# Window scores ahead of the transposes in each step of the prompt attention

## The chip, the cores and the metric

The kernel runs on 1 core of one Trainium2 chip. The metric is the device time in microseconds (us). Engines are named as in the profile: PE is TensorE (matmuls and transposes), PEld its weight loads, DVE VectorE, ACT ScalarE, POOL GpSimd, SP the engine that issues most DMAs. The engines run their own programs side by side and wait for each other by semaphores.

## The reference: what is computed

One step of a one-layer decoder for a prompt of 1024 tokens and for 8 decoded tokens: projections, retention, sparse attention with three branches (compressed, selected, window), the output projection and the MLP. The part that matters here is the prompt attention of two branches (heads of 64, 8 query heads in 2 groups of 4, blocks of 128 queries; the compressed branch has 16 keys a group):

```python
def sel_attend(q, kg, vg, pos_q, tok, ok):
    s = jnp.einsum('...qgrd,...qgskd->...qgrsk', q, kg).astype(jnp.float32) * SCALE
    ...
    p = jax.nn.softmax(s.reshape(s.shape[:-2] + (-1,)), axis=-1).reshape(s.shape)
    return jnp.einsum('...qgrsk,...qgskd->...qgrd', p.astype(vg.dtype), vg)

def window_attend(q, k, v, pos_q, pos_k):
    s = jnp.einsum('...qgrd,...kgd->...qgrk', q, k).astype(jnp.float32) * SCALE
    ...
    p = jax.nn.softmax(s, axis=-1)
    return jnp.einsum('...qgrk,...kgd->...qgrd', p.astype(v.dtype), v)

def nsa_combine(gates, o_cmp, o_sel, o_win):
    o = gates[..., 0:1] * o_cmp + gates[..., 1:2] * o_sel + gates[..., 2:3] * o_win
```

With 1024 tokens every earlier block is selected, so the selected branch of a query block i looks at key blocks 0 to i, and the window branch at the last five of them (four whole ones' worth of positions).

## The kernel before, in words

The program has four stages with a barrier of all engines between them: projection, the caches and the decoded tokens, the prompt attention (`stage_attend`), and the tail (output projection and MLP). The change lies in the third, on TensorE alone.

`stage_attend` makes 64 **steps**. A step k is one query block i (128 queries; they go from i = 7 down to 0, here called row blocks 7 to 0, eight steps each), one group g of two and one head r of four in it. The work of a step is spread over several turns of each engine's loop:

- **TensorE** makes the selected scores of step k (`sel_keys`, into banks 0 and 1 of the PSUM memory: two products for each stretch of up to 512 keys, since the keys are split in a high and a low part, and one that adds the causal mask; lines 1575 to 1587 and 1604). It makes the window scores (`other_keys`, banks 2 and 3; the same lines, with 1626 or 1629 for the mask); for r = 0 the scores of the compressed branch for all four heads follow them (`group_blocks`, lines 1611 and 1613). It transposes the probabilities of step k-2 (`turn`, line 1642, in groups of four blocks that go to banks 4 and 5 in turn; for the last head also line 1650, the compressed ones). And it makes a quarter of the products of the values with the probabilities of the group before (`output`, lines 1667 and 1671).
- **VectorE** takes the maximum of the selected scores (line 1790), scales the probabilities of step k-1 (1797 to 1804), for r = 0 also those of the compressed branch (1760 to 1768), then takes the maximum of the window scores (1816; for r = 0 also 1751 and 1753). For the third head it adds the halves of a finished group (1776, 1779). Once a row block, in its fourth step, it makes the low part of the next queries (1739); in step 21 it does so for the first tile of the output weights.
- **ScalarE** first copies the transposes of step k-2 out of PSUM (1707, and 1712 for the compressed ones), then makes the exponential of the selected scores of step k (1721) and that of the window scores (1727). A reading of the accumulator follows each exponential, and the semaphore `exps` counts both. For r = 0 the exponential of the compressed branch comes after (1730). Once a row block it makes the high part of the next queries (1692).

What may start when: the selected scores of k wait for the selected exponential of k-1, since it reads the banks that they overwrite; the window scores wait in the same way for the window exponential of k-1. The transposes of k-2 wait for VectorE's scaling of that step, and each group of them from the third on for ScalarE's copy of the one two before. The selected exponential of k stands in ScalarE's program behind the copies of the transposes of k-2. There are three buffers of probabilities.

The order on TensorE is written out by hand, in the loop at line 1675: selected scores of k, transposes of k-2, window scores of k, products with the values.

Of the kernel before, what the change touches and what calls it, by code (L numbers as in the profile page):

```python
# [1498 lines left out]
def stage_attend(nc, m, ps, io):  # L1499
# [10 lines left out]
    with Stage(nc, "att") as ctx:  # L1510
# [21 lines left out]
        steps = [(i, g, r) for i in ORDER for g in range(G) for r in range(R)]  # L1532
# [37 lines left out]
        def _(pe):  # L1570
# [104 lines left out]
            for k in range(len(steps) + 6):  # L1675
                if k < len(steps):
                    sel_keys(k)
                if 2 <= k < len(steps) + 2:
                    turn(k - 2)
                if k < len(steps):  # L1680
                    other_keys(k)

                if k >= R + 2:
                    output((k - 2) // R - 1, (k - 2) % R)

# [737 lines left out]
```

## Time and profile before

| what | us |
|---|---|
| median of 3 runs | 1821.07 (1820.65 to 1822.03) |
| the profiled execution | 1817.28 |
| its span | 1815.5 |
| attention stage, on TensorE | about 643 to 939 |
| TensorE busy in that stretch | 272.89 |
| VectorE busy in it | 218.76 |
| ScalarE busy in it | 190.25 |

The span runs from the first to the last instruction of the profiled execution. Busy times of an engine are added up in the stretch; those of TensorE overlap a little, since its matmuls are pipelined. In a timeline a row gives the start, the duration, and in brackets how long the engine had been idle before it and what it had waited for.

### The profile page before, as it was taken

Reading aid. Unit: us, or ns where it says so; the run is one execution under the profiler, and the core shown is the slowest. Engines: PE = TensorE matmul, PEld = TensorE weight load, DVE = VectorE, ACT = ScalarE, POOL = GpSimd, SP = SyncE. Lnnn points to the kernel's source line nnn. Section 1 sums busy time; section 2 is a strip of 40 time slices with the busy share of each in tenths; the row PEclk is TensorE's granted clock in tenths of the full one; section 3 lists DMA queues with packets and bytes.
Section 4 is the critical chain, followed back from the end, with each engine's and each line's share of the span. In section 5 each row is a group of like instructions: output and inputs, shape, how many; then the busy total and the mean of one; then the engine's idle time right before and its main releaser. Section 6 shows DMA issues by size and latency. Waiting matters only on the chain. (4 is left out here: it accounts for less than half of the span.)

```text
span 1815.5 us, 29532 instructions
## 1 busy us (share of the span) xinstructions
PE 1701.9 (94%) x11632; PEld 1513.5 (83%) x11632; DVE 838.9 (46%) x1607; ACT 617.1 (34%) x1189; POOL 148.8 (8%) x261
## 2 busy tenths in 40 slices
PE   5999999995999779999989999999999999999997
PEld 4989988994874655555559889999999999999997
DVE  5556342131116366777866674322332233223476
ACT  5222322210010156666646554202320232023343
POOL 1000000013534300000000110000000000000011
PEclk9999999997999799999999999999999999999999
DMA  8111011144966500000026633211111111111465
GB/s 293 47 48 48 24 48 42 47 105 113 239 186 193 153 15 1 1 1 1 1 76 188 171 118 89 58 47 48 47 47 47 47 47 47 47 47 47 116 175 164
DMA packets 215500, 148.98 MB, mean 82 GB/s; under 512 B 13565, under 2 KB 204882, under 8 KB 214978
## 3 DMA queue, kind: packets, MB, share of 16 engines
q1 hardware_dynamic: 180050, 99.38, 19.5%
q0 software_dynamic: 12848, 37.47, 6.7%
q10 hardware_dynamic: 22464, 10.23, 2.2%
q8 instruction: 93, 1.52, 0.4%
q14 instruction: 45, 0.37, 0.1%
HBM read 134.76 MB, written 16.47 MB: 83 GB/s over the span
## 5 line engine op out<-in xcount | busy, mean ns | idle before, releaser
L2120 PE MATMUL psum<-act_hi,whi 128*128 128x344 f32 x952 | 306.7, 322 | 5.3 <-issue 5.3
L2120 PE MATMUL psum<-act_hi,wlo 128*128 128x344 f32 x952 | 304.0, 319 | 0.0
L2120 PE MATMUL psum<-act_lo,whi 128*128 128x344 f32 x952 | 304.0, 319 | 0.0
L2237 DVE TENSOR_TENSOR wlo<-wraw,whi 128x1024 fp32r<-128x1024 f32 x111 | 136.0, 1225 | 255.4 <-ACT whi L2135 255.2
L2120 PE MATMUL psum<-hidden_hi,whi 128*128 128x344 f32 x768 | 246.4, 321 | 0.0
L2120 PE MATMUL psum<-hidden_hi,wlo 128*128 128x344 f32 x768 | 245.3, 319 | 0.0
L2120 PE MATMUL psum<-hidden_lo,whi 128*128 128x344 f32 x768 | 245.2, 319 | 0.0
L2135 ACT ACTIVATE whi<-wraw 128x1024 fp32r<-128x1024 f32 x111 | 117.4, 1057 | 339.7 <-PE psum L2120 327.6
L235 PE MATMUL psum<-act_hi,whi 128*128 128x344 f32 x648 | 214.0, 330 | 4.0 <-DVE act_lo L408 4.0
L235 PE MATMUL psum<-act_hi,wlo 128*128 128x344 f32 x648 | 207.6, 320 | 0.0
L235 PE MATMUL psum<-act_lo,whi 128*128 128x344 f32 x648 | 207.4, 320 | 0.0
L2120 PEld LDWEIGHTS psum<-act_hi,whi 128*128 128x128 f32 x952 | 178.9, 188 | 8.1 <-issue 6.8
L2120 PEld LDWEIGHTS psum<-act_hi,wlo 128*128 128x128 f32 x952 | 178.9, 188 | 0.0
L2120 PEld LDWEIGHTS psum<-act_lo,whi 128*128 128x128 f32 x952 | 178.8, 188 | 0.1
L2120 PEld LDWEIGHTS psum<-hidden_hi,whi 128*128 128x128 f32 x768 | 144.3, 188 | 0.2
L2120 PEld LDWEIGHTS psum<-hidden_lo,whi 128*128 128x128 f32 x768 | 144.2, 188 | 0.2
L2120 PEld LDWEIGHTS psum<-hidden_hi,wlo 128*128 128x128 f32 x768 | 144.3, 188 | 0.0
L235 PEld LDWEIGHTS psum<-act_hi,whi 128*128 128x128 f32 x648 | 122.4, 189 | 11.4 <-DVE act_lo L408 4.5
L235 PEld LDWEIGHTS psum<-act_lo,whi 128*128 128x128 f32 x648 | 122.4, 189 | 0.4
L235 PEld LDWEIGHTS psum<-act_hi,wlo 128*128 128x128 f32 x648 | 122.3, 189 | 0.0
L2156 ACT ACTIVATE relu_squared<-relu 128x344 f32<-128x344 f32 x96 | 47.3, 493 | 160.4 <-DVE relu L2263 160.4
L2273 DVE TENSOR_TENSOR hidden_lo<-relu_squared,hidden_hi 128x344 fp32r<-128x344 f32 x96 | 49.6, 517 | 98.5 <-ACT hidden_hi L2160 98.5
(389 smaller groups left out, 2475.4 us busy)
## 6 DMA issues: line engine op xcount, KB each, us to landing
wraw<-in_w_down SPq DMA_DIRECT2D x48, 512.0 KB, 3.6
wraw<-in_w_up SPq DMA_DIRECT2D x40, 512.0 KB, 4.0
wraw<-in_w_in SPq DMA_DIRECT2D x27, 512.0 KB, 3.8
wraw<-in_w_o SPq DMA_DIRECT2D x23, 512.0 KB, 3.8
h_features<-mixed_then_h POOLq DMA_DIRECT2D x24, 172.0 KB, 2.4
h_again<-h_features POOLq DMA_DIRECT2D x24, 172.0 KB, 2.8
x_rows<-in_x_prompt SPq DMA_DIRECT2D x4, 1024.0 KB, 9.1
dec_pages<-in_cache_sel_k SPq DMA_DIRECT2D x64, 64.0 KB, 3.2
```

The costliest lines, as they stand in the source:

```text
L235: last = pe.matmul(out, w[:, kt, :], x[:, kt, :], start=(kt == 0 and n == 0), stop=(kt == KT - 1 and n == 2))
L2120: last = pe.matmul(ps[:, u % 3, 0:TN], wt[:, kt, :], xt[:, kt, cols], start=(kt == 0 and i == 0), stop=(kt == KT - 1 and i == 2))
L2135: act.activation(m.whi[p % 2][:], wraw[raw_slot[p]][:], ACT.Copy).then_inc(hi_ready, 1)
L2156: act.activation(f[k % 3][:], r[k % 3][:], ACT.Square).then_inc(f_squared, 1)
L2237: dve.tensor_tensor(m.wlo[p % 2][:], wraw[raw_slot[p]][:], m.whi[p % 2][:].bitcast(F32), ALU.subtract).then_inc(lo_ready, 1)
L2273: dve.tensor_tensor(flo[:, n, chunk(c)], f[k % 3][:], fhi[:, n, chunk(c)].bitcast(F32), ALU.subtract).then_inc(f_lo, 1)
```

## The change

The window scores of step k move up in TensorE's loop: they now stand directly behind the selected scores of the same step, and the transposes of step k-2 come behind both. The products with the values stay last. Their waits move with them: the wait for the window exponential of step k-1 now stands ahead of the transposes. No other engine's program changes.

```diff
@@ -1675,11 +1675,9 @@
             for k in range(len(steps) + 6):
                 if k < len(steps):
                     sel_keys(k)
+                    other_keys(k)
                 if 2 <= k < len(steps) + 2:
                     turn(k - 2)
-                if k < len(steps):
-                    other_keys(k)
-
                 if k >= R + 2:
                     output((k - 2) // R - 1, (k - 2) % R)
```

TensorE's order before, in row block 3 at the first head of its second group (step 36). `sel_kT` and `win_kT` are the keys of the two branches, `att_p` the probabilities, `const` the identity for the transposes, `window_edges_bf` the masks, `cmp_kT_prompt` the compressed keys, `att_pT` the transposed probabilities; the last row is a part of the products with the values.

```order
2627 L1578 MATMUL psum<-sel_kT_hi,att_q_split_85 128x512
2628 L1578 MATMUL psum<-sel_kT_lo,att_q_split_85 128x512
2629 L1604 MATMUL psum<-window_edges_bf,ident_bf 128x128
2630 L1642 MATMUL psum<-const,att_p_9519 128x128 x8
2631 L1578 MATMUL psum<-win_kT_hi,att_q_split_85 128x512
2632 L1578 MATMUL psum<-win_kT_lo,att_q_split_85 128x512
2633 L1629 MATMUL psum<-window_edges_bf,ident_bf 128x128
2634 L1611 MATMUL psum<-cmp_kT_prompt,att_q_split_85 128x40 x4
2635 L1613 MATMUL psum<-att_cmp_bias,ident_bf 128x160
2636 L1671 MATMUL psum<-att_pT_9528,win_v_rows 64x512 x2
```

The same step on TensorE in the changed kernel:

```order
2627 L1578 MATMUL psum<-sel_kT_hi,att_q_split_85 128x512
2628 L1578 MATMUL psum<-sel_kT_lo,att_q_split_85 128x512
2629 L1604 MATMUL psum<-window_edges_bf,ident_bf 128x128
2630 L1578 MATMUL psum<-win_kT_hi,att_q_split_85 128x512
2631 L1578 MATMUL psum<-win_kT_lo,att_q_split_85 128x512
2632 L1629 MATMUL psum<-window_edges_bf,ident_bf 128x128
2633 L1611 MATMUL psum<-cmp_kT_prompt,att_q_split_85 128x40 x4
2634 L1613 MATMUL psum<-att_cmp_bias,ident_bf 128x160
2635 L1642 MATMUL psum<-const,att_p_9519 128x128 x8
2636 L1671 MATMUL psum<-att_pT_9528,win_v_rows 64x512 x2
```

The eight transposes moved from the place behind the selected scores to the place behind the five rows of the window scores and the compressed ones. In a step with another head than the first, the rows of lines 1611 and 1613 are not there, and the transposes move past three rows; the step after this one is such a step, and has the four compressed transposes (line 1650) as well. Before:

```order
2637 L1578 MATMUL psum<-sel_kT_hi,att_q_split_85 128x512
2638 L1578 MATMUL psum<-sel_kT_lo,att_q_split_85 128x512
2639 L1604 MATMUL psum<-window_edges_bf,ident_bf 128x128
2640 L1642 MATMUL psum<-const,att_p_9520 128x128 x8
2641 L1650 MATMUL psum<-const,att_p_cmp_9521 40x128 x4
2642 L1578 MATMUL psum<-win_kT_hi,att_q_split_85 128x512
```

And the same place of TensorE's program in the changed kernel:

```order
2637 L1578 MATMUL psum<-sel_kT_hi,att_q_split_85 128x512
2638 L1578 MATMUL psum<-sel_kT_lo,att_q_split_85 128x512
2639 L1604 MATMUL psum<-window_edges_bf,ident_bf 128x128
2640 L1578 MATMUL psum<-win_kT_hi,att_q_split_85 128x512
2641 L1578 MATMUL psum<-win_kT_lo,att_q_split_85 128x512
2642 L1629 MATMUL psum<-window_edges_bf,ident_bf 128x128
2643 L1642 MATMUL psum<-const,att_p_9520 128x128 x8
```

Both groups of transposes, of lines 1642 and 1650, now stand behind the window scores.

## Rows read from the trace of the kernel before

**Rows 1.** The page's first part: busy time of TensorE over the span.
```profile
PE 1701.9 (94%) x11632; PEld 1513.5 (83%) x11632; DVE 838.9 (46%) x1607; ACT 617.1 (34%) x1189; POOL 148.8 (8%) x261
```

**Rows 2.** Stretches: from:to, length, busy us of each engine, granted clock.
```profile
652.00:662.00 10.00, 6.80 (x30) 5.44 (x30) 5.20 (x9) 5.97 (x12) 0.00 (x0) 0.67 0.00 0
662.00:692.00 30.00, 25.72 (x159) 18.03 (x158) 21.88 (x43) 21.58 (x47) 0.00 (x0) 1.00 0.00 1
825.00:858.00 33.00, 32.66 (x181) 17.82 (x179) 26.03 (x68) 22.40 (x54) 0.00 (x0) 1.00 0.00 1
913.00:939.00 26.00, 23.48 (x119) 11.74 (x118) 18.35 (x72) 12.41 (x47) 0.00 (x0) 1.00 0.00 1
643.00:939.00 296.00, 272.89 (x1544) 166.45 (x1544) 218.76 (x542) 190.25 (x455) 0.00 (x0) 0.99 0.01 3
```

**Rows 3.** Waits from 692 to 939: total us, times, longest us.
```profile
ACT att_p L1727 <- DVE att_columns L1816: 24.2, 36, 1.8
ACT att_p L1727 <- DVE att_p_cmp L1753: 22.5, 14, 2.0
...
PE psum L1642 <- ACT att_pT L1707: 7.4, 25, 0.8
```

**Rows 4.** Timeline of TensorE in row block 7: start, duration, engine.
```profile
655.77 0.47 PE L1642 MATMUL psum<-const,att_p 128*128 128x128 f32 x1 [2.64 <-ACT att_pT L1707]
...
658.97 0.80 PE L1578 MATMUL psum<-sel_kT_hi,att_q_split 128*128 128x512 f32 x1 [0.57 <-ACT att_p L1721]
...
665.32 0.50 PE L1578 MATMUL psum<-sel_kT_hi,att_q_split 128*128 128x512 f32 x1 [1.01 <-ACT att_p L1721]
...
670.33 0.51 PE L1578 MATMUL psum<-sel_kT_hi,att_q_split 128*128 128x512 f32 x1 [0.19 <-ACT att_p L1721]
```

**Rows 5.** Timeline of row block 6, step 10, TensorE and then ScalarE.
```profile
700.53 0.51 PE L1578 MATMUL psum<-sel_kT_hi,att_q_split 128*128 128x512 f32 x1
...
703.22 0.42 PE L1585 MATMUL psum<-win_kT_hi,att_q_split 128*128 128x384 f32 x1
...
704.10 1.07 PE L1667 MATMUL psum<-att_p_cmpT,cmp_v_prompt 40*64 40x512 f32 x2
...
706.10 0.50 PE L1578 MATMUL psum<-sel_kT_hi,att_q_split 128*128 128x512 f32 x1
...
705.03 0.19 ACT L1721 ACTIVATION_READ_ACCUMULATOR att_p<-psum,att_columns 128x1 f32 x1
```

**Rows 6.** Timeline of row block 3, step 36, TensorE and then ScalarE.
```profile
840.38 0.50 PE L1578 MATMUL psum<-sel_kT_hi,att_q_split 128*128 128x512 f32 x1
...
841.02 1.04 PE L1642 MATMUL psum<-const,att_p 128*128 128x128 f32 x8
841.98 0.50 PE L1578 MATMUL psum<-win_kT_hi,att_q_split 128*128 128x512 f32 x1
...
843.65 1.08 PE L1671 MATMUL psum<-att_pT,win_v_rows 128*64 128x512 f32 x4
844.66 0.50 PE L1578 MATMUL psum<-sel_kT_hi,att_q_split 128*128 128x512 f32 x1
...
841.74 0.19 ACT L1727 ACTIVATION_READ_ACCUMULATOR att_p<-psum,att_columns 128x1 f32 x1
...
843.35 0.22 ACT L1721 ACTIVATION_READ_ACCUMULATOR att_p<-psum,att_columns 128x1 f32 x1
```

**Rows 7.** Timeline of row block 0, step 58, TensorE and then ScalarE.
```profile
917.44 0.39 PE L1575 MATMUL psum<-sel_kT_hi,att_q_split 128*128 128x256 f32 x1
...
918.24 0.39 PE L1575 MATMUL psum<-win_kT_hi,att_q_split 128*128 128x256 f32 x1
...
919.15 0.35 PE L1575 MATMUL psum<-sel_kT_hi,att_q_split 128*128 128x256 f32 x1 [0.34 <-ACT att_p L1721]
...
918.00 0.19 ACT L1727 ACTIVATION_READ_ACCUMULATOR att_p<-psum,att_columns 128x1 f32 x1
...
918.81 0.20 ACT L1721 ACTIVATION_READ_ACCUMULATOR att_p<-psum,att_columns 128x1 f32 x1
```

## The prediction

> **What bounds the kernel now.** I read the page first: TensorE is busy 94% of the span [rows 1]. Then the stretches of the attention stage, where the change lies: from 643 to 939 us TensorE is busy 272.9 of 296 us, and its spare time is spread unevenly: 0.3 us of 33 in the middle stretch, 2.5 of 26 in the last, 7.5 of 40 in the two opening ones, one of which ran at a granted clock of 0.67 [rows 2]. So over most of the stage TensorE's own work is the bound, and a new order of the same instructions can win at most what TensorE waits for: 23 us, a third of it in those two opening stretches. The list of waits says that little of it is for this cause: ScalarE waits 24.2 and 22.5 us for what VectorE makes of the window scores, but from 692 us on the transposes on TensorE wait only 7.4 us for ScalarE's copies [rows 3]. Those 46.7 us are idle time of an engine that is mostly not the bound. Last I read single steps on the timeline, to see which of two chains ends last in each.
>
> I name the parts of step k: **S**, TensorE starts the selected scores; **X**, ScalarE has finished the exponential of them (its read of the accumulator ends); **E**, the same for the window scores. TensorE may start S(k+1) after X(k), and the window scores of k+1 after E(k). ScalarE's program copies the transposes of step k-2 out before it makes the exponential of step k. That last order is what matters: **the transposes stand on the path to X**.
>
> **What the change does, part by part.** No instruction is added or removed on any engine. It moves the window scores (and, once in four steps, the four small products with the compressed keys and their bias) ahead of the transposes. Two things follow.
>
> (1) The path S, selected scores, transposes, copies, exponential, X gets longer by the time of what is put ahead of the transposes. In row block 6 a step takes 5.57 us (700.53 to 706.10); X is at 705.22, so 0.88 us of TensorE's work with the values covers X, 0.06 of it being the handoff (0.05 to 0.07 wherever TensorE does wait for X). The window scores take 704.10 - 703.22 = 0.88, about 0.82 without the switch to the output products [rows 5]. 0.82 against 0.82: nothing is lost, and nothing is left over. Row blocks 5 and 4 have 1.1 and 1.3 us of cover for the same 0.82, so their ordinary steps cost nothing. This cover is TensorE's products with the values; where these are short, it is gone.
>
> In the first head of a group (r = 0) 1.78 us goes ahead in the large blocks. Row block 6 has just as much cover (1.78 read the same way), block 4 only 1.3. For a block where it shows, row block 3: S 840.38, transposes from 841.02, window scores 841.98, products with the values from 843.65, next S 844.66. X is at 843.35 + 0.22 = 843.57; cover 1.09; put ahead 843.65 - 841.98 = 1.67 [rows 6]. Loss 1.67 - 1.03 = 0.64, less 0.16 that the transposes here waited for a late ScalarE and won't: about 0.5 us. The same sum in each block with r = 0 (two steps each) gives 0 to 0.2 in blocks 6 and 5, 0.6 in block 4, 0.4 to 0.5 in block 3, about 0.6 in blocks 2 and 1, 0.1 to 0.2 in block 0.
>
> In the small blocks the ordinary steps lose too. Row block 0: S 917.44, X 919.01, next S 919.15, which is the path itself with nothing to cover it. Its window scores (0.44 us to what follows them) go onto the path whole. They wait for E of the step before as well: that fell at 918.19, 0.75 after S; with that step, r = 1, longer by 0.2 it falls at 0.55, and 0.05 for the handoff makes 0.60, where the selected scores end at 0.41. So 1.57 + 0.19 + 0.44 + 0.06 = 2.26 for a period of 1.71 [rows 7]. In blocks 1 and 0 this happens in the steps with short products, two or three of each four; in blocks 3 and 2 in the fourth step of a group (0.5 us each).
>
> (2) The window scores now wait for E with the transposes queued behind them on TensorE; copies and X of that step wait for those. Before, the transposes were done while E was pending. Where E(k-1) falls after S(k) plus the selected scores, the difference is lost. That is the step after VectorE splits the next queries, once a block: in block 3 E is 841.74 + 0.19 = 841.93, and the window scores could otherwise have gone at 841.02 [rows 6]. 0.96 us with the handoff, and since this step is an r = 0 one without cover, all of it adds: with (1) this step goes from 4.28 to 5.73, +1.45. Read in the same way: +0.5 in block 6, 0 in block 5 in that step (its cover and a stall that goes away pay for it) but +0.85 two steps on, where VectorE splits the first output weights ahead of the window maximum, +1.0 in block 4, +0.6 in block 2 and +0.4 in block 1 (both stall over 1 us there now, which the new order partly saves).
>
> What is gained: TensorE's stalls between transposes, which came of ScalarE waiting for a late window exponential before the copies: 0.1 to 0.3 us in each second head of a group, some 1.5 us over blocks 6 to 3, taken off below.
>
> **The opening**, row block 7, has no products with the values yet in its first six steps, hence no cover: 665.32 to 670.33 is the path itself, 5.01 us with TensorE waiting 0.19 for X [rows 4]. The r = 0 step pays its whole 1.78 there. Against that, the transposes at 655.77 followed 2.64 us of waiting for ScalarE [rows 4], and now the window scores can fill part of that. At a full clock I get +1.9 us by the end of the block; if the stretch at 0.67 recurs after the same lull at 653 us [rows 2], its slower matmuls lie on a longer path, and I get +3.4. I take the middle, 2.6, as no row tells which.
>
> **The sum.** Each step was read as above (S, X, E, what goes ahead). In us, for r = 0, 1, 2, 3 of the first group and then of the second, (1), (2) and the gains together:
> block 6: 0.1, 0, 0, 0; 0.5, -0.1, 0, 0 = 0.5.
> block 5: 0, -0.1, 0, 0; -0.1, -0.1, 0.8, 0 = 0.5.
> block 4: 0.6, -0.3, 0, 0; 1.0, -0.3, 0, 0 = 1.0.
> block 3: 0.4, -0.2, 0, 0; 1.5, -0.1, 0.2, 0.6 = 2.4.
> block 2: 0.6, -0.1, 0, 0.5; 0.6, -0.1, 0.2, 0.5 = 2.2.
> block 1: 0.6, 0.4, 0, 0.3; 0.4, 0.4, 0.7, -0.1 = 2.7.
> block 0: 0.2, 0.2, 0.5, 0.1; 0.1, 0.1, 0.8, -0.8 = 1.2.
> With 2.6 of block 7 that is 13.1 us. The -0.8 is the last step, whose exponentials end earlier and whose transposes waited for them. The end of the stage is a barrier, and the next stage's first weight load is issued behind it, so all of it reaches the end. The profiled execution took 1817.28 us (span 1815.5), and would take 1830.4; the median of the runs is 3.8 us above that execution, which I carry over: 1821.07 + 13.1 = 1834.
>
> Bounds: below, if ScalarE's and VectorE's freed waits serve better than I count (each term of (1) 0.1 us smaller over 64 steps and the opening at full clock): +6. Above, if each handoff costs 0.1 more, and the opening falls to the low clock a second time (the one slow stretch of 10 us lost about 3): +22.
>
> **A rule on the clock.** The rows: after 653 us TensorE waited 2.64 us and then ran at 0.67 of full speed, between its levels 1.2 and 2.4 GHz; at 26 busy of 30 us and 23.5 of 26 it ran at 1.00 [rows 2, 4]. By my sum the last two blocks fall to some 83% busy, below either. The Trainium skill (TensorE: Matmul & The Clock Gate, "A second HAM failure mode: psum-queue depth-cycling") says that many short idles between groups of matmuls can make the clock swing. By it this change would be worse than my sum. The trace does not show it at 86 or 90% busy.
>
> **Rivals.**
> - *The tail loses its clock*. Mechanism: blocks 1 and 0 wait some 0.4 us more in most steps, the gate shuts, matmuls take up to twice as long (the first product of the selected scores took 0.80 us at 658.97, at the low clock, and 0.50 at 665.32 [rows 4]). 45 us of TensorE work in the last two blocks, half of it slow: +20 to +25 on top of part of the sum, so 1858. Against it: 1.00 at 23.5 of 26 us [rows 2]. Chance 0.08.
> - *Faster.* ScalarE no longer waits for window maxima [rows 3], and all 7.4 us of stalls on TensorE's transposes shrink, 5 us of them, if the longer path stays covered everywhere. Place: the r = 0 and r = 1 steps and those behind the query splits. It decides wherever the cover exceeds what is put ahead; I find that only in blocks 6 to 4, and there TensorE is full. 1816. Chance 0.07.
> - *Absorbed.* TensorE's records overlap, so the true cover may be longer than 0.88 and VectorE's and ScalarE's earlier finish may pay in the small blocks; only the opening and the split steps remain, +2 to +5: 1824. Chance 0.10.
> - That the change does nothing is excluded: the rows of the order differ in all but the first two steps.
>
> **How the numbers follow.** Forecast 0.75, at 1834, own range 1827 to 1844. From 0.2% (3.6 us, about what a measurement tells from no change) on: slower 0.75 + 0.08 + 0.04 of the absorbed case = 0.87; same 0.06, the rest of it; faster 0.07. The range 1825 to 1845 leaves out the fast and the clock case and a bit of each side.
>
> **What would show it.** In the profile after: stage longer by 11 to 18 us, TensorE's busy time in it unchanged; a new wait of the window scores for the window exponential (L1727's line), near 1 us once a block; the wait for the window maxima on ScalarE nearly gone and that of its copies for the transposes longer; steps of blocks 6 and 5 as long as before; those of block 0 near 2.3 for 1.7 us; r = 0 of block 3 near 5.2 to 5.7. I am wrong if the small blocks keep their periods, if blocks 6 and 5 change by over 2 us in sum, or if stretches at 0.5 clock appear late in the stage.

## The result: 1.1% slower, and where it went in the profile after

The changed kernel took 1839.76 us (median of 4 runs, 1833.67 to 1842.71), the kernel before 1820.86 us in the same comparison (4 runs, 1817.46 to 1822.03): a ratio of 1.0110, with a 95% interval of 1.0097 to 1.0122, or +19 us where I had forecast +13. The profiled execution of the changed kernel took 1842.71 us, 25.4 us more than the profiled one of before, so its rows show more than the median does. The first part of its page, beside [rows 1]:

```profile
PE 1722.1 (94%) x11632; PEld 1525.3 (83%) x11632; DVE 837.4 (45%) x1607; ACT 614.4 (33%) x1189; POOL 148.9 (8%) x261
```

TensorE has the same 11632 matmuls and is busy 94% again, but for 20.2 us longer. The same instructions can only be busy longer if some ran at a lower clock, or if more of each one's recorded time is waiting in the pipeline. The stretches of the attention stage of the changed kernel say which (from:to, length, busy us of TensorE, its weight loads, VectorE, ScalarE and GpSimd, granted clock, DMA share, GB/s):

```profile
643.00:652.00 9.00, 7.31 (x27) 5.86 (x28) 3.92 (x7) 2.40 (x6) 0.00 (x0) 0.61 0.21 61
652.00:662.00 10.00, 6.70 (x31) 4.58 (x30) 6.47 (x14) 6.99 (x14) 0.00 (x0) 0.84 0.00 0
662.00:672.00 10.00, 8.36 (x37) 6.96 (x37) 7.16 (x13) 3.76 (x8) 0.00 (x0) 0.67 0.00 0
672.00:682.00 10.00, 7.61 (x44) 5.93 (x43) 5.11 (x13) 6.11 (x14) 0.00 (x0) 0.82 0.00 0
...
692.00:901.00 209.00, 196.48 (x1103) 115.69 (x1101) 148.95 (x345) 133.00 (x304) 0.00 (x0) 1.00 0.00 1
...
914.00:927.00 13.00, 10.12 (x53) 5.59 (x49) 8.94 (x29) 5.95 (x19) 0.00 (x0) 0.87 0.00 1
927.00:941.00 14.00, 13.62 (x53) 7.42 (x53) 6.12 (x25) 4.55 (x17) 0.00 (x0) 0.63 0.00 0
941.00:959.00 18.00, 15.54 (x79) 7.82 (x77) 13.43 (x55) 9.06 (x38) 0.00 (x0) 1.00 0.01 2
```

A shorter stretch inside the low one, and the whole stage:

```profile
928.00:937.00 9.00, 9.00 (x30) 4.91 (x29) 3.52 (x15) 1.51 (x5) 0.00 (x0) 0.51 0.00 0
644.10:962.90 318.80, 290.12 (x1544) 173.57 (x1544) 216.55 (x540) 187.34 (x455) 0.00 (x0) 0.95 0.01 3
```

TensorE is busy for 290.1 us of the stage, with the same 1544 matmuls that took 272.9 us before [rows 2]. Before, one stretch in the opening ran low (0.67) and the last 26 us at 1.00 [rows 2]. Now all four stretches of the opening are below full clock, and a second low part has come at 914 to 941 us, 9 us of it at 0.51, the lower of the two levels. Between them, from 692 to 914 us, the clock is 1.00, so what is lost there is lost to order alone. I split the stage by row block, from TensorE's first selected scores of each block to those of the next (block 0 to the end of the last product with the values):

| row block | before, us | after, us | difference | forecast |
|---|---|---|---|---|
| 7 | 44.62 | 51.03 | +6.4 | +2.6 |
| 6 | 46.82 | 47.62 | +0.8 | +0.5 |
| 5 | 45.57 | 46.58 | +1.0 | +0.5 |
| 4 | 41.81 | 43.14 | +1.3 | +1.0 |
| 3 | 34.22 | 36.77 | +2.6 | +2.4 |
| 2 | 29.83 | 32.21 | +2.4 | +2.2 |
| 1 | 25.22 | 31.37 | +6.2 | +2.7 |
| 0 | 26.73 | 30.06 | +3.3 | +1.2 |

The blocks that ran at full clock (6 to 2) came to +8.1 for a forecast of +6.6. Those with low stretches (7, 1, 0) came to +15.9 for +6.5. The rest of the 25.4 lies outside: the stage starts 0.75 us later, and less than 1 us comes behind it.

The waits of the changed kernel from 700 to 957 us, beside [rows 3]:

```profile
ACT att_pT L1705 <- PE psum L1642: 91.0, 64, 6.5
...
ACT att_p L1725 <- DVE att_columns L1814: 8.9, 13, 1.3
...
PE psum L1642 <- ACT att_pT L1705: 6.3, 25, 0.3
...
PE psum L1578 <- ACT att_p L1725: 3.6, 4, 1.3
```

Lines behind the change are two lower here: L1705 is ScalarE's copy of the transposes, L1719 and L1725 its exponentials of the selected and the window scores. For the kernel before, two more rows of the view of [rows 3] belong beside them:

```profile
ACT att_pT L1707 <- PE psum L1642: 32.2, 42, 1.8
...
PE psum L1578 <- ACT att_p L1727: 2.3, 3, 1.1
```

ScalarE's 46.7 us of waiting for what VectorE makes of the window scores shrank to 8.9 us, and its waiting for the transposes grew from 32.2 to 91.0 us. That is why removing a wait is not the same as gaining time: ScalarE's idle time moved from ahead of the window exponential to ahead of the copies. TensorE's own wait for copies hardly changed (7.4 to 6.3). What grew are its waits for the two exponentials. For the window exponential it waited 2.5 us before, 2.3 of them in the row above (steps 44, 52 and 54), and 5.2 now, since steps 12, 20, 22, 28 and 36 have come to them. For the selected one it waited 0.8 us before and 6.4 now.

Three places show what became of single steps. First the chain at full clock, in block 3, step 36, TensorE of the changed kernel (start, duration, engine), beside [rows 6]:

```profile
851.07 0.51 PE L1578 MATMUL psum<-sel_kT_hi,att_q_split 128*128 128x512 f32 x1
...
852.61 0.49 PE L1578 MATMUL psum<-win_kT_hi,att_q_split 128*128 128x512 f32 x1 [0.74 <-ACT att_p L1725]
...
854.19 1.04 PE L1642 MATMUL psum<-const,att_p 128*128 128x128 f32 x8
855.16 1.08 PE L1671 MATMUL psum<-att_pT,win_v_rows 128*64 128x512 f32 x4
856.63 0.50 PE L1578 MATMUL psum<-sel_kT_hi,att_q_split 128*128 128x512 f32 x1 [0.40 <-ACT att_p L1719]
```

The window scores wait 0.74 us for E of the step before, with the transposes queued behind them; those start 3.12 us after the selected scores instead of 0.64, and the next step waits 0.40 us for X. Its period is 5.56 us; before it was 4.28, and I had forecast 5.73. Second the chain without cover, block 0, step 58, beside [rows 7]:

```profile
941.63 0.39 PE L1575 MATMUL psum<-sel_kT_hi,att_q_split 128*128 128x256 f32 x1
...
942.65 0.39 PE L1642 MATMUL psum<-const,att_p 128*128 128x128 f32 x2
943.96 0.35 PE L1575 MATMUL psum<-sel_kT_hi,att_q_split 128*128 128x256 f32 x1 [0.91 <-ACT att_p L1719]
```

The period is 2.33 us for 1.71 before and 2.26 forecast: the path through transposes, copy and exponential is the whole step, and TensorE's wait for X grew from 0.34 to 0.91. Third the low stretch late in the stage, steps 52 to 56 of the changed kernel:

```profile
914.80 0.39 PE L1578 MATMUL psum<-sel_kT_hi,att_q_split 128*128 128x256 f32 x1
...
916.65 0.39 PE L1578 MATMUL psum<-win_kT_hi,att_q_split 128*128 128x256 f32 x1 [1.28 <-ACT att_p L1725]
...
918.98 1.97 PE L1671 MATMUL psum<-att_pT,win_v_rows 128*64 128x512 f32 x4
920.88 0.58 PE L1578 MATMUL psum<-sel_kT_hi,att_q_split 128*128 128x256 f32 x1
...
927.38 0.36 PE L1578 MATMUL psum<-sel_kT_hi,att_q_split 128*128 128x256 f32 x1 [1.23 <-ACT att_p L1719]
...
930.95 1.97 PE L1671 MATMUL psum<-att_pT,sel_v_rows 128*64 128x512 f32 x2
```

Behind a wait of 1.28 us the products with the values take 1.97 us for four, which take 1.08 at full clock (step 36 above); behind one of 1.23 us two of them take 1.97 (1.07 in step 10 of [rows 5]). Step 52 took 6.08 us for 4.57 before, step 55 5.46 for 3.44, step 56 5.90 for 3.29. Of the +6.1 us in these three, the order by itself accounts for 0.3, as the pair of kernels with late splits below shows; the rest is the late window exponential and the clock.

### The profile page after: what moved, and what is told of

The parts are those of the page before. It is cut to its first block and busy times, and to the rows that moved or that the text cites. A ratio compares the mean times of both kernels' runs of the same rounds, so it can differ in the third digit from the quotient of the medians.

```text
span 1841.0 us, 29532 instructions
## 1 busy us (share of the span) xinstructions
PE 1722.1 (94%) x11632; PEld 1525.3 (83%) x11632; DVE 837.4 (45%) x1607; ACT 614.4 (33%) x1189; POOL 148.9 (8%) x261
## 3 DMA queue, kind: packets, MB, share of 16 engines
q1 hardware_dynamic: 180050, 99.38, 19.2%
## 5 line engine op out<-in xcount | busy, mean ns | idle before, releaser
L1705 ACT ACTIVATE att_pT<-psum 128x512 f32<-128x512 f32 (+2 forms) x152 | 76.3, 539 | 111.4 <-PE psum L1642 109.9
```

The lines of the kernel that those rows point to most:

```text
L1705: act.activation(pT[(t // R) % 2][:, a:b, t % R, :], ps[:, 4 + n % 2, 0:(b - a) * P].rearrange("p (a n) -> p a n", n=P), ACT.Copy).then_in ...
```

## The experiments

My theory after reading these rows: (a) a longer path to X, (b) window scores that wait for a late window exponential, as forecast, and (c) a clock that falls after lulls, which I had given 0.08. The rival for (c) was that the opening and the tail had other waits that I had not read. Each comparison has its own runs of the kernel before, with medians of 1819.67, 1819.08 and 1818.94 us; a kernel of one is set against a kernel of another by what each is above its own kernel before (the changed kernel: +18.9).

**The order by place.** Three kernels use the new order in some blocks and the old in the others, by one condition on the step:

```diff
             for k in range(len(steps) + 6):
+                ahead = k < len(steps) and 2 <= steps[k][0] <= 6
                 if k < len(steps):
                     sel_keys(k)
+                if ahead:
                     other_keys(k)
                 if 2 <= k < len(steps) + 2:
                     turn(k - 2)
+                if k < len(steps) and not ahead:
+                    other_keys(k)
```

*mid_only*, blocks 6 to 2, as shown:

> The new order only in row blocks 6 to 2, the old one in 7, 1 and 0. Theory (the longer path through the transposes, at a full clock): the five blocks lose what they lost in the profile of the changed kernel, 0.8 + 1.0 + 1.3 + 2.6 + 2.4 = 8 us, so +8 us over the kernel before (6 to 10), with a granted clock as before and block 1 and 0 unchanged. Rival (the loss is the clock's, wherever TensorE waits): no low stretch in these blocks, so +3 at most, or a new low stretch in them and over +12.

Measured: 1830.75 us, 1.0073 [1.0056, 1.0090]. Blocks 7 to 0 took 44.6, 47.7, 46.6, 43.2, 36.8, 33.5, 25.2 and 26.7 us, so +9.4 in the five blocks and nothing elsewhere. The median is +11.1, above the 6 to 10 that I expected; the profiled execution was the fastest of the four (1826.44). Of the +9.4 in its blocks 1.25 is one step, number 44, with 6.71 us where the changed kernel's profile has 5.46:

```profile
878.73 0.44 PE L1578 MATMUL psum<-win_kT_hi,att_q_split 128*128 128x384 f32 x1 [1.19 <-ACT att_p L1729]
...
879.25 1.44 PE L1611 MATMUL psum<-cmp_kT_prompt,att_q_split 128*128 128x40 f32 x8
```

The eight small products take 1.44 us behind the wait of 1.19, and took 1.04 in step 36 above. Without that step's slowing, +8.2 remain: the 8.1 of the changed kernel once more. That part is the order, whatever the clock does.

*ends_only*, the same condition with blocks 7, 1 and 0:

> The new order only in row blocks 7, 1 and 0. Theory: the path costs 2 us in block 7 and 4 in blocks 1 and 0, and the rest up to the measured +19 is the clock: +11 us (7 to 16), with stretches at a low clock in the opening and possibly behind the query split of block 1 (step 52), and executions that differ by some us. Rival (path alone): +6 with a clock as before.

Measured: 1834.08 us, 1.0075 [1.0049, 1.0101]: 52.0 us in block 7, 29.2 in block 1, 27.5 in block 0, the others within 0.05 us of before. So +12.1 in the three, beside +15.9 in the changed kernel's profile. The opening repeats at 52.0, step 4 at 9.31 us for 5.01. The tail lost less (+4.8 for +9.5), with one low stretch (0.87 from 914 to 927 us) instead of two. What lies in these blocks is theirs alone, and its size varies. The median is +14.4, within the 7 to 16 expected. With mid_only's +11.1 the two parts come to 25.5 for the changed kernel's 18.9; with four runs each, spread over 7 to 9 us, the medians do not say whether the parts add up, and the blocks of the profiles (9.4 and 12.1 for 24.0) nearly do.

*covered_only*, heads r = 1, 2, 3 of blocks 6 to 4, where by my steps nothing is on the path:

> The new order only in the second to fourth heads of row blocks 6 to 4, where TensorE's products with the values cover it; but the steps keep their neighbours' old order. Theory (only uncovered path costs): 0 us against before, -1 to +1; the steps of these blocks keep their periods within 0.1 us. Rival (each move costs a switch or a handoff of its own, 0.2 us and more): 18 steps, +4 us.

Measured: 1822.88 us, 1.0017 [1.0002, 1.0031], +3.2 to its own kernel before, and +2.9 us in these blocks. I expected none. Two things make it up. Every step in the new order is some 0.05 us longer, those left in the old order are not (step 12 has 6.34 for 6.33, step 13 5.94 for 5.89). And three steps are longer by 0.7 to 0.8: step 22 (6.20 for 5.37), where VectorE splits the first output weights (my prediction had +0.85 there), and steps 25 and 29 (6.43 for 5.76, 6.31 for 5.63):

```profile
788.93 0.45 PE L1585 MATMUL psum<-win_kT_hi,att_q_split 128*128 128x384 f32 x1 [0.62 <-ACT att_p L1729]
```

Step 24 (r = 0) has its window scores late, in the old order, so its window exponential is late (E at 788.89), and the new order of step 25 waits for it. A mixed order pays at its seams; this is not a cost of the change as made.

**The late window exponential.** *split_late_after* is the changed kernel with VectorE's split of the next queries and of the first output weights moved behind the maximum of the window scores:

```diff
-                if k % 8 == 3 and k // 8 + 1 < NB:
-                    split_q(k // 8 + 1)
-                if k == 21:
-                    dve.wait_ge(first_hi, 1)
-                    dve.tensor_tensor(m.first_lo[:], m.w_first[:], m.first_hi[:].bitcast(F32), ALU.subtract).then_inc(first_lo, 1)
                 if k < len(steps):
...
                     dve.tensor_reduce(c[:, 2:3], scores(2, min(i + 1, KW)), AX.X, ALU.max, negate=True).then_inc(maxima, 1)
+                if k % 8 == 3 and k // 8 + 1 < NB:
+                    split_q(k // 8 + 1)
+                if k == 21:
+                    dve.wait_ge(first_hi, 1)
+                    dve.tensor_tensor(m.first_lo[:], m.w_first[:], m.first_hi[:].bitcast(F32), ALU.subtract).then_inc(first_lo, 1)
```

> The changed kernel, with VectorE's split of the next queries (and of the first output weights) moved behind the window maximum of the same step. Theory: the window exponential ends earlier there, so the waits of the window scores for it (0.43, 0.44, 0.78, 0.46, 0.92, 1.38 and 1.46 us beyond the selected scores in the profile after) go: -5.5 us against the changed kernel, and with the 1.46 us lull in block 1 gone its low clock as well in part, so 1833 us (1829 to 1836), +12 over before. Rival (these waits lie beside other work or the clock falls anyway): 1839, as the changed kernel.

Measured: 1832.23 us, 1.0084 [1.0066, 1.0101], +12.6 to its own kernel before where the changed kernel has +18.9, so 6.3 us less (the expectation had 5.5 and a part of the clock): what mechanism (b) said. Blocks 7 to 0: 52.0, 47.2, 45.3, 42.6, 35.8, 30.9, 26.4, 28.6. Step 36 now reads:

```profile
847.37 0.51 PE L1578 MATMUL psum<-sel_kT_hi,att_q_split 128*128 128x512 f32 x1
...
847.99 0.47 PE L1578 MATMUL psum<-win_kT_hi,att_q_split 128*128 128x512 f32 x1
...
851.99 0.50 PE L1578 MATMUL psum<-sel_kT_hi,att_q_split 128*128 128x512 f32 x1 [0.40 <-ACT att_p L1719]
```

The wait of 0.74 is gone (4.62 us for the step), the 0.40 for X stayed: the two mechanisms are separate. And the clock from 914 to 941 us is back:

```profile
914.00:927.00 13.00, 11.43 (x68) 6.59 (x66) 9.38 (x36) 7.01 (x23) 0.00 (x0) 1.00 0.00 1
927.00:941.00 14.00, 12.57 (x67) 6.58 (x65) 10.19 (x44) 7.22 (x29) 0.00 (x0) 1.00 0.00 1
```

The opening is as low as before it (0.73, 0.50, 0.67, 0.87 from 643 to 682 us), since the splits lie behind it. And one low stretch was left at the very end, 0.81 from 941 to 950 us, with the last step at 8.74 us for the 7.62 of the changed kernel.

*split_late_before* is the same edit on the kernel before:

> The kernel before, with only VectorE's split of the next queries and of the first output weights moved behind the window maximum. Theory: TensorE's stalls between transposes at steps 44 and 52 (1.2 and 1.3 us) and smaller ones at 36 and 12 go: -2.5 us against before (-4 to -1). Rival: the next selected maximum comes later by the same time and the sum is unchanged, 0.

Measured: 1815.20 us, 0.9980 [0.9969, 0.9990], faster than the kernel before, step 44 at 3.66 us for 4.89 and step 52 at 3.21 for 4.57. The late exponential had cost the old order too. This pair isolates (a), since neither kernel has (b). Step by step, split_late_after less split_late_before, in us over the two groups of each block:

| block | r = 0 | r = 1 | r = 2 | r = 3 | sum |
|---|---|---|---|---|---|
| 6 | 0.06 | 0.07 | 0.12 | 0.10 | 0.35 |
| 5 | 0.12 | 0.11 | 0.05 | 0.08 | 0.36 |
| 4 | 0.80 | -0.19 | 0.09 | 0.10 | 0.80 |
| 3 | 0.76 | 0.19 | 0.20 | 0.64 | 1.79 |
| 2 | 1.02 | 0.28 | 0.12 | 0.89 | 2.31 |

(a) is 5.6 us in blocks 6 to 2. The other 2.5 of their 8.1 are what (b) costs more in the new order (4.5 us, the changed kernel less split_late_after) than the late exponentials had cost in the old one (2.0).

**The clock of the opening.** *fill_after* is the changed kernel with products that nothing reads, into a free bank, behind the transposes of the first five steps:

```diff
+            def fill(k):
+                q = q_split[(NB - 1) % 2][:, 0, 0, :]
+                for x in range(4 if k < 2 else 6):
+                    pe.matmul(ps[:, 7, :], q, sel_hi[:, 0, 0:512], start=True, stop=True, skip_group_check=True)
...
                 if 2 <= k < len(steps) + 2:
                     turn(k - 2)
+                if k < 5:
+                    fill(k)
```

> The changed kernel, with products of no use (4 of 512 columns behind steps 0 and 1, 6 behind steps 2 to 4, into a bank that is free then) put where TensorE waits for the selected exponential in the opening. Theory (the opening's loss beyond 2 us is the clock, which falls in TensorE's waits): the clock of the opening stays near 1.00 and row block 7 takes some 46.5 us in place of 51.0, so -4.5 us against the changed kernel. Rival (the opening's loss is the path): row block 7 takes 51 us or more, 1839 or above.

Measured: 1838.23 us, 1.0094 [1.0069, 1.0118]. The opening did most of what was expected: block 7 went from 51.0 to 47.6 us (46.5 expected) though TensorE has more to do. Step 6, behind the last filler, ran low (7.22 us for 5.90). The clock was

```profile
643.00:652.00 9.00, 6.60 (x37) 5.07 (x38) 4.67 (x11) 3.21 (x10) 0.00 (x0) 1.00 0.21 61
652.00:662.00 10.00, 7.17 (x39) 4.87 (x37) 6.25 (x14) 6.87 (x14) 0.00 (x0) 1.00 0.00 0
662.00:672.00 10.00, 8.96 (x60) 7.10 (x60) 8.68 (x16) 5.14 (x11) 0.00 (x0) 1.00 0.00 0
672.00:682.00 10.00, 7.52 (x42) 5.53 (x40) 5.32 (x12) 6.82 (x16) 0.00 (x0) 0.96 0.01 2
682.00:692.00 10.00, 9.75 (x49) 6.16 (x49) 6.03 (x12) 5.93 (x13) 0.00 (x0) 0.87 0.00 0
...
877.00:890.00 13.00, 11.52 (x55) 5.81 (x54) 9.12 (x25) 6.62 (x20) 0.00 (x0) 0.87 0.00 0
```

The median did not follow: it is +19.2 to its own kernel before, where the changed kernel has +18.9 and 4.5 less were expected. In the profile the stage did follow: it is 3.7 us shorter than the changed kernel's, 3.5 of them in block 7. Step 44 ran low here (6.71 us) and so did the tail (0.87 and 0.76 from 914 to 941 us), but blocks 6 to 0 come to 267.5 us for 267.7 in the changed kernel's profile, so other low stretches do not explain it. With four runs each, spread over 7 and 9 us, what the filler brings to the total is not shown.

*open_old* has the old order in steps 0 to 5 and the new from step 6 on:

```diff
+                ahead = k < len(steps) and k >= 6
```

> The new order from step 6 on, the old one in the opening's six steps. Theory: row block 7 takes 44.6 to 45 us as before, all other blocks as in the changed kernel: -6.3 us against it. Rival (the start of the stage falls to the low clock whatever the order): -2 us.

Measured: 1835.29 us, 1.0083 [1.0059, 1.0107]; block 7 back at 44.2 us, with step 44 (6.72) and step 52 (6.66) at low clock behind it. It is +16.2 to its own kernel before, 2.7 less than the changed kernel where 6.3 were expected, with executions from 1828.69 to 1839.74 us; the two intervals overlap. The opening's share is right in the profile, and step 44 falls to the low clock in this one too.

*split_fill_after* joins the late splits and the filler, so both places of lulls are gone at once:

> The changed kernel with both edits: the query splits behind the window maximum, and the products of no use in the opening's waits. Theory (three parts: longer path, window exponentials behind the splits, low clock): only the first part is left, at a granted clock near 1.00 over the stage: row blocks 7 to 0 at some 47, 47.2, 45.3, 42.6, 35.8, 30.9, 26.4, 28.6 = 304 us against 294.8 before, so +9 us over before (7 to 12). Rival (a low stretch comes somewhere whatever is filled): +12 us or more.

Measured: 1828.89 us, 1.0063 [1.0047, 1.0079], with the clock in rows:

```profile
643.00:652.00 9.00, 6.96 (x37) 5.07 (x37) 5.09 (x11) 3.65 (x9) 0.00 (x0) 1.00 0.22 61
...
914.00:927.00 13.00, 10.91 (x62) 6.17 (x61) 9.36 (x37) 7.21 (x26) 0.00 (x0) 1.00 0.00 1
927.00:941.00 14.00, 12.58 (x66) 6.70 (x67) 10.52 (x42) 6.87 (x29) 0.00 (x0) 1.00 0.01 2
```

It is 1.00 in each stretch from 643 to 941 us. Blocks 7 to 0 took 45.8, 47.2, 45.3, 42.6, 35.8, 30.9, 26.4 and 27.5 us, 301.6 in all for 294.8 before. Thirteen of TensorE's waits for an exponential stand in it from step 37 on (0.17 to 1.23 us, the longest ahead of step 55), all at full clock. The new order is slower than the kernel before by 10 us, 6.8 of them in the stage, with no low stretch in it up to 941 us: that is path, and the opening with its 45.8 us is now near the 44.6 + 1.9 of my sum.

*split_fill_before* is the late splits and a filler on the kernel before (4 products behind the first two steps each, 8 within the transposes of the first head, 2 behind step 3):

> The kernel before with the query splits late and products of no use in the waits of steps 0, 1, 2 and 3. Theory: the opening stays at the full clock; its slow steps 2 and 3 (8.0 and 6.4 us) go to about 7 and 5.1: -2 us against split_late_before, so 1813 us (-6 against before; -8 to -4). Rival: the filler delays the waits' ends and the gain is 0, 1815 or above.

Measured: 1814.19 us, 0.9976 [0.9965, 0.9987], the lowest median of the study, 4.8 us below the kernel before and so 23.7 below the changed one. Block 7 took 42.8 us for 44.6 before. To the kernel with late splits alone it is 1.0 us, for the 2 that were expected, and less than the intervals tell apart, although its clock was 1.00 from 643 to 927 us. The same late splits and nearly the same filler stand in split_fill_after: between the two, the order (and where the filler lies in it) makes 14.7 us of median.

**Shortening the path from ScalarE's side.** If (a) is the copies ahead of the selected exponential, then making that exponential first, in the steps whose transposes are few, should give the path back. *actfirst_small*, on the changed kernel, from step 34 on:

```diff
+                first = 2 <= k < len(steps) and first_group[k - 1] - first_group[k - 2] <= 2
+                if first:
+                    selected(k)
                 if k >= 2:
                     t = k - 2
...
+                    if not first:
+                        selected(k)
```

`selected` holds the three lines that stood ahead of the window exponential (its wait, the wait for the maximum, the exponential of the selected scores); between the two places stand the copies of step t.

> The changed kernel, with ScalarE making the selected exponential ahead of its copies of the transposes from step 34 on (where a step's transposes fill two banks at most). Theory (the transposes cost because they stand on the path to this exponential): the blocks 3 to 0, 130 us in the profile after, drop to 118 or 120, what is left being the waits for the window exponential behind the query splits: -11 us against the changed kernel. Rival (what costs is the window scores' wait with the transposes behind it, or VectorE): the blocks keep 128 us or more, since copies and window exponential only end later.

Measured: 1835.16 us, 1.0075 [1.0052, 1.0098]; blocks 3 to 0 took 130.9 us for 130.4 in the changed kernel, where 118 to 120 were hoped for. The profiled execution was the slowest of the five (1846.58); the median is +16.1 to its own kernel before, 2.8 less than the changed kernel, where 11 less were expected. Steps bound by X alone did get faster (step 39 3.21 for 3.77, step 58 1.60 for 2.33, step 62 1.61 for 2.60). But now the window exponential stands behind the copies, and the window scores of the new order wait for it (0.28 us in step 40). Since two stretches also ran low here (0.69 from 890 to 901 and 0.65 from 927 to 941 us), the same idea was tried where the lulls are gone. *split_actfirst_mixed* has late splits, the new order in blocks 3 to 0 only, and the exponential first from step 34:

> Late splits; the new order on TensorE in blocks 3 to 0 alone, with ScalarE's selected exponential ahead of its copies from step 34 on. Theory (the path through the transposes is gone and the splits no longer delay the window exponential): blocks 3 to 0 near 114 us as in split_late_before, so 1815 to 1818. Rival (the window exponential, now behind the copies, takes the place of that path): 117 us and more, 1820 or above.

Measured: 1819.09 us, 1.0006 [0.9996, 1.0015]; blocks 3 to 0 took 118.2 us, and 113.5 in the kernel with late splits and the old order. Its rows in block 0, TensorE:

```profile
916.78 0.39 PE L1575 MATMUL psum<-sel_kT_hi,att_q_split 128*128 128x256 f32 x1
...
917.52 0.39 PE L1575 MATMUL psum<-win_kT_hi,att_q_split 128*128 128x256 f32 x1 [0.17 <-ACT att_p L1738]
...
918.38 0.36 PE L1575 MATMUL psum<-sel_kT_hi,att_q_split 128*128 128x256 f32 x1
...
919.21 0.39 PE L1575 MATMUL psum<-win_kT_hi,att_q_split 128*128 128x256 f32 x1 [0.29 <-ACT att_p L1738]
```

Step 58 is 1.60 us, shorter than the 1.71 of the old order, and the wait for X is gone; what is left are waits for E of 0.17 and 0.29. By its blocks the rival of that expectation held (117 us and more; the median lies just under the 1820 that it named): the end of the window exponential takes the place of X. TensorE waits for it in ten steps from 40 on, 3.4 us in all.

*split_actfirst_before* is the control, late splits and the exponential first in the old order:

> The kernel before with late splits, and ScalarE's selected exponential ahead of its copies from step 34 on. Theory (TensorE bounds blocks 3 to 0 except in steps with short products, which end 0.1 to 0.2 us behind the exponential): -1 us against split_late_before. Rival (the window exponential ends later and the window scores wait for it, as in actfirst_small): +2 us or more.

Measured: 1815.69 us, 0.9987 [0.9976, 0.9998], with blocks within 0.05 us of the kernel with late splits alone. Neither side of the expectation: the reordered ScalarE brings nothing and costs nothing where the transposes stand first.

## Why the prediction was right, and where it was not

**The direction and the mechanism.** TensorE's middle stretch was full before [rows 2], and ScalarE's and VectorE's waits were idle time off the bound [rows 3]. ScalarE's waits came out as I had said: those for window maxima nearly gone, those for the transposes much longer. TensorE's wait for the window exponential came where I had it, but it was new only in blocks 6 to 3; steps 44 and 52 had it before, as my own text on the small blocks says. Single steps came out within 0.2 us of their sums: step 12 6.82 (6.33 plus 0.5), step 22 6.21 for 5.37 (forecast 6.22), step 36 5.56 (5.73), step 58 2.33 (2.26), the last step -1.0 (-0.8). The fast rival and the absorbed one are out: blocks 6 to 2 alone lost 8 us at full clock.

**The middle blocks: 8.1 us for 6.6, with two terms wrong.** The pair with late splits puts (a) at 5.6 us in blocks 6 to 2 and (b) at 2.5. My terms had 4.3 us for the steps with a late E (12, 20, 22, 28, 36, 44), where 3.9 came, and 2.3 for all the rest of these blocks, where 4.1 came. So the first part was a little too high and the second much too low. The step that failed is "what is gained", 0.1 to 0.3 us in each second head: over blocks 6 to 2 I took off 1.4 us there. Measured, the second heads of block 4 gained 0.19 together, those of blocks 6 and 5 lost 0.05 each, where TensorE is full, and those of blocks 3 and 2 lost 0.05 to 0.15. The second is "nothing is lost, and nothing is left over" for ordinary covered steps. They lost 0.05 each. Step 10 of the changed kernel, beside [rows 5]:

```profile
707.76 0.50 PE L1578 MATMUL psum<-sel_kT_hi,att_q_split 128*128 128x512 f32 x1
...
708.72 0.42 PE L1585 MATMUL psum<-win_kT_hi,att_q_split 128*128 128x384 f32 x1
...
709.52 1.04 PE L1642 MATMUL psum<-const,att_p 128*128 128x128 f32 x8
...
711.39 1.07 PE L1667 MATMUL psum<-att_p_cmpT,cmp_v_prompt 40*64 40x512 f32 x2
...
713.39 0.50 PE L1578 MATMUL psum<-sel_kT_hi,att_q_split 128*128 128x512 f32 x1
```

The window scores take 0.80 without the switch to the output products, close to my 0.82; they saved 0.08. But that switch was not removed, it now stands behind the transposes, and they take 1.87 to the output products (1.70 to the window scores before, 703.22 less 701.52). I moved the cost of a neighbourhood out of one place and did not put it in at the other. covered_only ties the 0.05 to the order, step by step.

**The opening: the term "2.6, and 3.4 with a low stretch" failed.** Block 7 lost 6.4. At full clock (split_fill_after) the block took 45.8, or 1.2 above the before whose own low stretch stands in it, for my +1.9. Beside the old order at full clock (42.8 in split_fill_before) the new one costs 3.0. What was mis-sized is the clock, by an estimate from these blocks 5.2 us of the changed kernel's 51.0 and 1.8 of the 44.6 before: I let one stretch recur, while in the changed kernel all four stretches of the opening were below 1.00, since its steps now end in waits of 1.5 to 1.9 us; two of them on TensorE of the changed kernel, steps 4 and 5:

```profile
667.99 0.50 PE L1578 MATMUL psum<-sel_kT_hi,att_q_split 128*128 128x512 f32 x1 [1.46 <-ACT att_p L1719]
...
677.19 0.50 PE L1578 MATMUL psum<-sel_kT_hi,att_q_split 128*128 128x512 f32 x1 [1.73 <-ACT att_p L1719]
```

The step between them took 9.20 us. At full clock it takes 6.64 (split_fill_after), and 7.03 at 0.96 in fill_after; I had 6.8, 5.01 plus 1.78.

**The tail: the rival's chance was too small.** Block 1 lost 6.2 for 2.7 and block 0 3.3 for 1.2; without steps 52, 55 and 56 the two lost 3.3 for the 3.5 of my terms. I had set the clock rival at 0.08, as one event that halves the last two blocks for 20 to 25 us. What came was a part of it, at most 5.8 us over three steps. My argument against it was the clock of 1.00 at 23.5 busy of 26 us [rows 2], a mean over a stretch, and it does not speak of a single lull: the step that began it stood in my own sum as a wait on the window scores, at +0.4 for step 52 (+0.6 for 44), and I never put the two side by side. By the rule of the Trainium skill that I cited (TensorE: Matmul & The Clock Gate, "A second HAM failure mode: psum-queue depth-cycling"), many short idles can make the clock swing. The runs bear it out in part only. The clock did swing, but the low parts late in the stage came behind waits of 0.9 us and more, and the short waits of the new order stand at 1.00 in split_fill_after. With the late waits gone, steps 52 to 56 ran at 1.00.

**The signs I had named.** I wrote that the stage would be 11 to 18 us longer with TensorE's busy time in it unchanged, and that stretches at 0.5 clock late in the stage would show me wrong. In the profile the stage is 24.0 us longer, TensorE is busy 17.3 us longer in it, and 928 to 937 us ran at 0.51. So this sign came, though the number held. Blocks 6 and 5 changed by 1.8 us in sum, just within the 2 that I had set.

**The numbers.** 1834 with 1825 to 1845 held 1839.76. It did so partly because the range was wide enough for a term that I had named and priced too low. At full clock (the paired medians of 1828.89 and 1814.19, late splits and filler in both), the order costs 14.7 us; against the kernel before, about 10. The remaining 9 of the changed kernel are its waits for late exponentials and its low stretches.

**What stays open.** Which lull the clock falls behind is not settled: step 44 waited 1.19 us for the window exponential in mid_only, fill_after and open_old and ran low, and waited the same 1.19 in the changed kernel's profile and did not. The wait of 1.23 us ahead of step 55 was followed by a low stretch in the changed kernel (5.46 us) and in fill_after (5.81), and by none in ends_only, open_old, split_late_after and split_fill_after (3.31 each, the wait 1.23 or 1.24). So the length of a wait alone does not tell. Each profile shows one execution and one such pattern; the executions of the changed kernel, from 1833.67 at a mean clock of 0.978 to 1842.71 at 0.970, say that it differs between them. Of the 14.7 us between the two kernels with late splits and filler 11.6 lie in the stage (644.52 to 946.13 less 643.80 to 933.84). Of the rest, the profiles have 0.7 ahead of the stage and 1.6 behind it, which I cannot explain. Whether less of ScalarE's work on the path (copies by VectorE in the small blocks, say) would turn the new order into a gain was not tried.

## What to carry to other kernels

When work moves ahead of a step on an engine that is busy everywhere, ask in each step what covers the path that it lengthens (here the products with the values: 0.88 us in block 6, nothing in block 0), and read the cost from that step and not from the waits that vanish on the other engines. A wait that gets other instructions queued behind it needs its own check: what makes the event late is often cheap to move (two edits on VectorE gave 6.3 us back here, each kernel beside its own kernel before, and 3.9 us to the kernel that never had the change). And where a change turns steps into waits of over a microsecond on TensorE, look at the clock behind each such wait, not over the mean of the stretch, and give it a price even where a single profile does not show it.

## What the runs showed of the hardware

- The granted clock fell behind single waits of 1.2 to 1.3 us late in the stage (four products in 1.97 us for 1.08), in some executions and not in others: the same wait of 1.23 us ahead of step 55 stood at full clock in four kernels. I had expected it only of the longer lulls of the opening, such as the 2.64 us of [rows 4].
- Products that nothing reads raised the clock from 643 to 682 us to 0.96 to 1.00 from 0.61 to 0.84 and made block 7 shorter by 3.5 us, at a cost of 26 more matmuls. On the kernel before, with late splits in both, they made block 7 1.8 us shorter and the median 1.0 us lower, within the error.
- What the filler gave in block 7 was not seen in the medians of the changed kernel (+19.2 with it, +18.9 without, four runs each). With the late splits in both kernels it was +10.0 for +12.6, each beside its own kernel before, and the intervals overlap.
- Where transposes are followed by products with 64-column weights instead of score products, a step is 0.05 us longer at the same set of instructions (step 10: 1.87 against 1.70 to the next kind, 0.08 and 0.03 saved elsewhere).
